# Attention with two heads per step: paired score matmuls on two halves of the array rows, one key tile, statistics for two heads at once

### Which function is being tuned?

```python
def _scores(q, k):
    return jnp.einsum("bqhgd,bkhd->bhgqk", q, k, preferred_element_type=jnp.float32)

def _sink_softmax(score_parts, sink):
    ...
    p = jax.nn.softmax(jnp.concatenate(score_parts + [col], axis=-1), axis=-1)
...
    def block(i):                       # 128 queries; keys: 256 latent (masked by a window) and 256 context
        ...
        s_band = jnp.where(valid, _scores(qb, kb), NEG_INF)
        s_ctx = _scores(qb, kc)
        p_band, p_ctx = _sink_softmax([s_band, s_ctx], sink)
        return _attend([p_band, p_ctx], [vb, vc])
```

### Which lines change?

Steps are now pairs of heads (16 steps m). The even head's scores contract over array rows 0 to 63 and the odd head's over 64 to 127, both with one key tile whose two halves hold the same keys; the zero halves, their memsets and half of the key copies are gone. A step has two maxima, one statistics instruction for both heads and one more for the sink's exponent, two exps and one small exp, two scalings, eight transposes into two banks, two copies, and the values of the pair. Four tiles hold scores and four hold probabilities; the value products use banks 6 and 7. TensorE issues the scores of step m+1, then the values of step m-1, then the transposes of step m.

```diff
@@ -164,8 +164,9 @@
         cnt_i = sb("cnt_i", [P, NE], I32)
         more = sb("more", [P, NE + 4], I32)
         first = sb("first", [P, NE + 4], I32)
-        stat = sb("stat", [P, NX, 4, NH])
-        mx = sb("mx", [P, 2])
+        stat = sb("stat", [P, NX, 5, NH])
+        mx = sb("mx", [P, 4])
+        nsink = sb("nsink", [P, NH])
 
         bank = [es.enter_context(nc.psum_tensor(f"bank{i}", [P, HALF], FP32)) for i in range(8)]
 
@@ -206,13 +207,13 @@
         wo = R[:, 0:8192].rearrange("p (j n) -> p j n", j=KD)
         kd = P1[:, 0:2048].rearrange("p (t k u d) -> p t k u d", t=NT, k=NKV, u=2)
 
-        kT = [w[:, 2048:4096].rearrange("p (k n) -> p k n", k=NKV) for w in (P1, P2)]
+        kT = P1[:, 2048:4096].rearrange("p (k n) -> p k n", k=NKV)
         vv = V[:, 4096:5120].rearrange("p (t n) -> p t n", t=NT)
         qr = V[:, 5120:7168].rearrange("p (t n) -> p t n", t=NX)
         rt = V[:, 7168:8192]
         qT = E[:, :].rearrange("p (j t) -> p j t", j=KD)
-        Sm = [R[:, 8192 + HALF * i:8192 + HALF * (i + 1)] for i in range(2)]
-        Pm = [R[:, 9216 + HALF * i:9216 + HALF * (i + 1)] for i in range(2)]
+        Sm = [R[:, 8192 + HALF * i:8192 + HALF * (i + 1)] for i in range(4)]
+        Pm = [P2[:, 2048 + HALF * i:2048 + HALF * (i + 1)] for i in range(4)]
         PT = [R[:, 10240 + HALF * i:10240 + HALF * (i + 1)] for i in range(2)] + [rt[:, HALF * i:HALF * (i + 1)] for i in range(2)]
         mask = R[:, 11264:12288].rearrange("p (b n) -> p b n", b=NX)
         oT = P2[:, 0:2048].rearrange("p (j t) -> p j t", j=KD)
@@ -273,10 +274,9 @@
         comb_done = sem("comb_done")
         qkv_in, wo_in, mask_in = sem("qkv_in"), sem("wo_in"), sem("mask_in")
         proj_ps, v_copied, k_ready, kT_ps, kT_ready = sem("proj_ps"), sem("v_copied"), sem("k_ready"), sem("kT_ps"), sem("kT_ready")
-        kT_zero = sem("kT_zero")
         q_ready, qT_ps, qT_ready = sem("q_ready"), sem("qT_ps"), sem("qT_ready")
         s_ps, s_ready, p_ready, pT_ps, pT_ready, o_ps = (sem(n) for n in ("s_ps", "s_ready", "p_ready", "pT_ps", "pT_ready", "o_ps"))
-        sinkexp, normed, oT_ready = (sem(n) for n in ("sinkexp", "normed", "oT_ready"))
+        normed, oT_ready, stat_order = (sem(n) for n in ("normed", "oT_ready", "stat_order"))
         vec1_in, fin_in = sem("vec1_in"), sem("fin_in")
         out_ready, out_done = sem("out_ready"), sem("out_done")
         dve_order, act_order = sem("dve_order"), sem("act_order")
@@ -575,11 +575,6 @@
                             pool.dma_start(dst, row(src, P)).then_inc(vec1_in, 16)
 
             moe_rows(0)
-            pool.wait_ge(xn_ready, 2 * NT)
-            pool.wait_ge(xT_ps, 2 * NT)
-            nc.gpsimd.memset(kT[0][HD:P, :, :], 0.0).then_inc(kT_zero, 1)
-            pool.wait_ge(proj_ps, 8)
-            nc.gpsimd.memset(kT[1][0:HD, :, :], 0.0).then_inc(kT_zero, 1)
             moe_rows(1)
 
 
@@ -718,43 +713,45 @@
                 nc.scalar.activation(vv[:, t, :], bank[b][:, 256:512], ACT.Copy).then_inc(v_copied, 1)
             for n, (t, b, _) in enumerate(KV_BANKS):
                 act.wait_ge(kT_ps, n + 1)
-                for odd in range(2):
-                    half = slice(HD * odd, HD * (odd + 1))
-                    last = nc.scalar.activation(kT[odd][half, :, t * P:(t + 1) * P], bank[b][half, :].rearrange("p (k t) -> p k t", k=NKV), ACT.Copy)
-                last.then_inc(kT_ready, 1)
+                nc.scalar.activation(kT[:, :, t * P:(t + 1) * P], bank[b][:, :].rearrange("p (k t) -> p k t", k=NKV), ACT.Copy).then_inc(kT_ready, 1)
             for n, (t, h, b, which) in enumerate(Q_BANKS):
                 act.wait_ge(qT_ps, n + 1)
                 nc.scalar.activation(qT[:, 4 * h:4 * h + 4, t * P:(t + 1) * P], bank[b][:, :].rearrange("p (k t) -> p k t", k=4), ACT.Copy).then_inc(qT_ready, 1)
 
-            def probs(n):
-
-                b, h = n // NH, n % NH
-                act.wait_ge(s_ready, n + 1)
-                if n >= 2:
-                    act.wait_ge(pT_ps, n - 1)
-                nc.scalar.activation(Pm[n % 2], Sm[n % 2], ACT.Exp, bias=stat[:, b, 1, h:h + 1],
-                                     accum_out=stat[:, b, 0, h:h + 1]).then_inc(p_ready, 1)
-                nc.scalar.activation(stat[:, b, 2, h:h + 1], stat[:, b, 1, h:h + 1], ACT.Exp, bias=sink_b[:, h:h + 1]).then_inc(sinkexp, 1)
-
-            def probs_T(n):
-                act.wait_ge(pT_ps, n + 1)
-                if n >= 4:
-                    act.wait_ge(o_ps, n // 2 - 1)
-                nc.scalar.activation(PT[n % 4], bank[4 + 2 * (n % 2)][:, :], ACT.Copy).then_inc(pT_ready, 1)
-
-            def mixed(t, h):
-
-                act.wait_ge(o_ps, 8 * t + 4 * (h + 1))
-                nc.scalar.activation(oT[:, 4 * h:4 * h + 4, t * P:(t + 1) * P], bank[4 * t + 2 * h + 1][:, :].rearrange("p (k t) -> p k t", k=4), ACT.Copy).then_inc(oT_ready, 1)
-
-            for n in range(NX * NH):
-                probs(n)
-                if n:
-                    probs_T(n - 1)
-                if n % 8 == 5 and n > 8:
-                    mixed((n - 8) // NH, (n - 8) % NH // 8)
-            probs_T(NX * NH - 1)
-            mixed(NX - 1, 1)
+            def probs(m):
+
+                b, h = 2 * m // NH, 2 * m % NH
+                act.wait_ge(s_ready, m + 1)
+                if m >= 2:
+                    act.wait_ge(pT_ps, m - 1)
+                for hh in range(2):
+                    i = 2 * (m % 2) + hh
+                    nc.scalar.activation(Pm[i], Sm[i], ACT.Exp, bias=stat[:, b, 1, h + hh:h + hh + 1], accum_out=stat[:, b, 0, h + hh:h + hh + 1])
+                nc.scalar.activation(stat[:, b, 2, h:h + 2], stat[:, b, 4, h:h + 2], ACT.Exp).then_inc(p_ready, 1)
+
+            def probs_T(m):
+
+                act.wait_ge(pT_ps, m + 1)
+                if m >= 2:
+                    act.wait_ge(o_ps, m - 1)
+                for hh in range(2):
+                    last = nc.scalar.activation(PT[2 * (m % 2) + hh], bank[4 + hh][:, :], ACT.Copy)
+                last.then_inc(pT_ready, 1)
+
+            def mixed(g):
+
+                t, h = g // 2, g % 2
+                act.wait_ge(o_ps, 4 * (g + 1))
+                nc.scalar.activation(oT[:, 4 * h:4 * h + 4, t * P:(t + 1) * P], bank[6 + g % 2][:, :].rearrange("p (k t) -> p k t", k=4), ACT.Copy).then_inc(oT_ready, 1)
+
+            for m in range(NX * NH // 2):
+                probs(m)
+                if m:
+                    probs_T(m - 1)
+                if m % 4 == 1 and m > 4:
+                    mixed(m // 4 - 1)
+            probs_T(NX * NH // 2 - 1)
+            mixed(3)
             second_norm(1, range(NX), NT)
             moe_act(1)
 
@@ -1003,39 +1000,46 @@
                 pe.wait_ge(q_ready, n + 1)
                 transposes(bank[b], [qr[:, t, (4 * h + i) * P:(4 * h + i + 1) * P] for i in range(4)], qT_ps)
             pe.wait_ge(kT_ready, NT)
-            pe.wait_ge(kT_zero, 2)
             pe.wait_ge(qT_ready, 4)
 
-            def scores(n):
-                b, h = n // NH, n % NH
-                if n >= 2:
-                    pe.wait_ge(s_ready, n - 1)
-                nc.tensor.matmul(bank[2 * (n % 2)][:, :], qT[:, h // 2, b * P:(b + 1) * P], kT[h % 2][:, h // GROUP, :],
-                                 start=True, stop=True).then_inc(s_ps, 1)
+            def scores(m):
+
+                b, pair = 2 * m // NH, m % (NH // 2)
+                if m >= 2:
+                    pe.wait_ge(s_ready, m - 1)
+                for hh in range(2):
+                    rows = slice(HD * hh, HD * (hh + 1))
+                    last = nc.tensor.matmul(bank[2 * (m % 2) + hh][:, :], qT[rows, pair, b * P:(b + 1) * P], kT[rows, 2 * pair // GROUP, :],
+                                            start=True, stop=True)
+                last.then_inc(s_ps, 1)
 
             def values(m):
 
-                b, pair = 2 * m // NH, m % (NH // 2)
-                pe.wait_ge(pT_ready, 2 * m + 2)
+                pair = m % (NH // 2)
+                pe.wait_ge(pT_ready, m + 1)
+                if m % 4 == 0 and m >= 8:
+                    pe.wait_ge(oT_ready, m // 4 - 1)
                 kv = 2 * pair // GROUP
                 for k in range(4):
                     for hh in range(2):
-                        last = nc.tensor.matmul(bank[4 * b + 1 + 2 * (pair // 4)][HD * hh:HD * (hh + 1), (pair % 4) * P:(pair % 4 + 1) * P],
-                                                vv[:, k, kv * HD:(kv + 1) * HD], PT[(2 * m + hh) % 4][:, k * P:(k + 1) * P],
+                        last = nc.tensor.matmul(bank[6 + m // 4 % 2][HD * hh:HD * (hh + 1), (pair % 4) * P:(pair % 4 + 1) * P],
+                                                vv[:, k, kv * HD:(kv + 1) * HD], PT[2 * (m % 2) + hh][:, k * P:(k + 1) * P],
                                                 start=(k == 0), stop=(k == 3))
                 last.then_inc(o_ps, 1)
 
             scores(0)
-            scores(1)
-            for n in range(NX * NH):
```

(64 more changed lines are left out.)

### Where does the old version spend its time?

How to read it: one execution, slowest core, us unless ns; L and a number is a source line. 1 busy time by engine, 2 the same in 40 slices (tenths; PEclk the granted TensorE clock), 3 DMA queues, 4 the chain that set the end, 5 groups by cost and what they waited for, 6 DMA issues and landing times.

```text
span 1237.0 us, 13524 instructions
## 1 busy us (share of the span) xinstructions
PE 923.4 (75%) x3886; PEld 412.4 (33%) x3887; DVE 437.3 (35%) x816; ACT 255.3 (21%) x474; POOL 237.7 (19%) x328
## 2 busy tenths in 40 slices
PE   1797888718962978988897469888927996887760
PEld 1454544303430323323332134454412332222220
DVE  0269999995641101100110053476241010000003
ACT  2122232224120110001011042466120111110002
POOL 3433543342003111211111310000012111111102
PEclk9799989858975989999998779899967999888885
DMA  9956544659365999865999733400385869999954
GB/s 337 429 208 265 225 190 170 255 206 379 147 271 210 338 381 386 317 237 204 374 406 397 291 146 153 204 2 1 137 331 194 317 239 395 397 394 395 406 227 153
DMA packets 51826, 331.26 MB, mean 268 GB/s; under 512 B 7808, under 2 KB 7872, under 8 KB 22592
## 3 DMA queue, kind: packets, MB, share of 16 engines
q1 hardware_dynamic: 33344, 278.41, 56.5%
q0 software_dynamic: 17184, 51.80, 12.1%
q10 hardware_dynamic: 1248, 0.38, 0.1%
HBM read 304.26 MB, written 26.30 MB: 267 GB/s over the span
## 4 chain that ended last, share of the span: by engine, by line
PE 40%; DMA 28%; issue 14%; DVE 11%; ACT 2%; POOL 1%; SPq 1%; DVEq 1%; POOLq 1%; ACTq 0%
DMA W<-in_moe_w_up 22%; PE bank L896 13%; PE bank L860 7%; PE bank L905 6%; PE bank L996 5%; DMA W<-in_conv_w_pw 4%; PE bank L780 3%; DVE P L1105 2%; PE bank L1013 2%; PE bank L830 1%; PE bank L1023 1%; DVE odd_sum L1105 1%; DMA W<-xs_d,slot 1%; DVE W L1329 1%; POOL xs_d L504 1%
## 5 line engine op out<-in xcount | busy, mean ns | idle before, releaser
L896 PE MATMUL bank<-W,P 128*64 128x512 f32 x1280 | 300.6, 628 | 66.4 <-DMA W<-in_moe_w_up 60.9
L896 PEld LDWEIGHTS bank<-W,P 128*64 128x64 f32 x1280 | 98.6, 145 | 263.0 <-issue 194.0
L905 PE MATMUL bank<-W,P 128*64 128x512 f32 x640 | 145.4, 603 | 10.3 <-issue 5.4
L1246 DVE TENSOR_TENSOR P<-P,bank 128x256 f32<-128x256 f32 x32 | 13.5, 421 | 389.3 <-ACT P L678 389.3
L830 PE MATMUL bank<-W 128*128 128x512 f32 x256 | 120.6, 632 | 6.4 <-DMA W<-in_conv_w_pw 6.4
L830 PEld LDWEIGHTS bank<-W 128*128 128x128 f32 x256 | 80.8, 317 | 48.7 <-issue 23.5
L510 POOL DMA_DIRECT2D P<-xs_d x78 | 41.1, 527 | 274.1 <-issue 271.4
L1105 DVE SCALAR_TENSOR_TENSOR odd_sum<-vpad,wdw,odd_sum 128x512 f32<-128x512 f32 x80 | 91.8, 1147 | 0.0
L860 PE MATMUL bank<-W,P 128*128 128x512 f32 x192 | 85.4, 608 | 6.6 <-ACT P L646 5.9
L1105 DVE SCALAR_TENSOR_TENSOR P<-vpad,wdw,P 128x512 f32 x88 | 89.5, 1018 | 0.0
L514 POOL DMA_DIRECT2D xs_d<-E x80 | 42.4, 530 | 219.9 <-ACT E L683 91.4
(11 more groups left out here) (234 smaller groups left out, 831.1 us busy)
## 6 DMA issues: line engine op xcount, KB each, us to landing
W<-in_moe_w_gate SPq DMA_DIRECT2D x32, 2048.0 KB, 10.1
W<-in_moe_w_up SPq DMA_DIRECT2D x32, 2048.0 KB, 14.6
W<-in_moe_w_down SPq DMA_DIRECT2D x32, 2048.0 KB, 21.9
W<-in_w_mod SPq DMA_DIRECT2D x16, 2048.0 KB, 11.5
xs_d<-E POOLq DMA_DIRECT2D x80, 128.0 KB, 6.4
P<-xs_d POOLq DMA_DIRECT2D x78, 128.0 KB, 6.7
W<-in_w_mod SPq DMA_DIRECT2D x8, 1024.0 KB, 20.5
E<-in_w_mod SPq DMA_DIRECT2D x8, 1024.0 KB, 14.0
```

The source lines that it names most:

```text
L896: last = nc.tensor.matmul(bank[s][TILE * fh:TILE * (fh + 1), :].rearrange("p (g f) -> p g f", g=2), XT[xt][:, j, h, :], gu_w[slot][:, :, 4 ...
L905: last = nc.tensor.matmul(bank[2 + s][TILE * nh:TILE * (nh + 1), :], HT[s][:, j, h, :], d_w[slot][:, 2 * h + j, nh * HALF:(nh + 1) * HALF] ...
```

### What were the times without the change?

| | before |
|---|---|
| median of 3 runs | 1236.94 us |
| the runs | 1231.79, 1236.94, 1239.06 us |
| span of the profiled execution | 1237.0 us |
| TensorE matmul busy | 923.4 us (75%) |
| VectorE busy | 437.3 us (35%) |
| ScalarE busy | 255.3 us (21%) |
| first score matmul, first matmul of the output projection | 792.40, 869.96 us |

### What did the forecast say?

No engine full; a serial chain over TensorE and VectorE bounds the attention loop. Fifteen periods add 19 us, filling and draining 3, fewer copies give back 2.4: net about plus 20, 1257 us, range 1244 to 1277.

### What happened to the run time?

Run time went up by 0.79%.

| | before | changed |
|---|---|---|
| median | 1236.94 us (5 runs, 1231.79 to 1239.59) | 1245.98 us (5 runs, 1242.69 to 1249.53) |
| ratio, 95% interval | 1 | 1.0079 [1.0051, 1.0107] |
| span of the profiled execution | 1237.0 us | 1241.3 us |

What follows compares the result with a forecast made beforehand.

Steps and rivals of the forecast that it cites:

- the direction: Sign predicted for the whole kernel's time: slower with chance 0.87, same 0.06, faster 0.07.
- serial chain: Attention loop: transposes, both heads' scores, two maxima, small statistics and two scalings in series, 5.8 us per pair.
- the period: One repeat of the attention loop for two heads: 5.8 us predicted, 1.25 above the 4.56 before.
- the periods: Attention loop: 1.25 us more per pair over fifteen repeats, 19 us added.
- the ends: Start and end of the attention loop: filling and draining by pairs adds 3 us.
- the copies: Ahead of the attention loop: four copies of 0.59 us fewer, giving back 2.4 us.
- The paired scores: Both heads' score matmuls in the loop: three slots of 0.43 plus 0.3 latency, 1.6 us.
- VectorE's part: Loop, scores to scaled: 1.79 us plus 0.7 for a maximum, 0.2 extra step, 0.5 scaling, 3.2 us.
- The clock: TensorE in the loop, busy near 3.1 of 5.8 us: a clock dropping in gaps could add 10 us or more.
- The way to the other side: Loop: scores overlap fully, VectorE's small steps hide, period 4.5 us, saved copies make 1234 us; faster given 0.07.

### Why the direction was right and the size wrong

**The main cause: two heads in every link of a serial chain.** The forecast named it: a pair's scores are issued only one pair ahead, behind the transposes, and VectorE masks the next pair before it scales this one, so that all of these follow each other. The trace of the changed kernel shows exactly these links (eight transposes, both heads' scores, two maxima, two scalings), 5.15 us for two heads against 4.56 before, 8.2 us over fourteen periods. That the order and not the pairs is at fault was shown by one altered line: with the scores issued two pairs ahead the same paired kernel took 1216.5 us against 1233.5 before (ratio 0.9867, interval 0.9848 to 0.9886), with a period of 3.29 us. The changed kernel, with one pair of lookahead, took 1246.0 us against 1236.9 (ratio 1.0079, interval 1.0051 to 1.0107). One pair ahead is the same distance in heads as before, but not in steps, and it is steps that cover the latency.

**The step that failed: the period was forecast at 5.8 us and is 5.15.** Forecast was plus 20 us in all, measured plus 9.0. Two links were too large, 0.7 us a period together; with one repeat fewer the term came down from 19 us to 8.2. Taken as a whole, the forecast's 19 for the periods, plus 3 for the ends, minus 2.4 for the copies, stands against 8.2, minus 0.3 and minus 2.9 in the profiled executions. That is 5.0 us; the lower clock adds 5.6, which makes 10.6 us for the stage, beside 9.0 in the medians.

- *The paired scores, forecast 1.6 us, took 1.18 to the start of VectorE (840.25 to 841.43).* The forecast read the sixteen value matmuls' 1.02 us as nine slots, in which only the second matmul of one head overlaps the first of the other, and so counted three slots of 0.43 for the scores. That reading was wrong already in the kernel before: two value matmuls are under way at 833.9, four at 834.0 and six at 834.12, so they start two by two, in eight slots and some latency. The scores do the same: two matmuls start together at 840.3 and the other two at 840.8, two slots, so two heads cost what one did. With both heads on the same rows the first four matmuls took 1.97 us at the full clock instead of 1.14; with all 128 rows for each head the four took 1.73 us in the steady loop instead of 1.08. The Trainium skill, page "TensorE: Matmul & The Clock Gate", section "Part 3: Packing small matmuls — row/col tiling", says that matmuls on different row groups of the array run concurrently. By that rule two heads take the time of one; the trace agrees, with 1.14 against 1.97 us.
- *VectorE's part, forecast 3.2 us, took 2.95 (841.43 to 844.38).* It was 1.79 for one head; the second maximum adds 0.62 and not 0.7 (its start follows the first by 0.62, for a busy time of 0.69), the second scaling 0.39 and not 0.5 (0.88 for two against 0.49 for one), the further statistics step 0.19, and the other small steps are 0.04 shorter together.

**Fourteen repeats, not fifteen, and the ends.** The forecast had fifteen periods, and 3 us for filling and draining by pairs. Outside fourteen equal periods the changed kernel has one last step of 3.36 us, the kernel before a first one of 3.34 and a last one of 1.68: 1.7 us less. The first transposes came 0.4 us later after the first scores, and the end took 0.9 us longer, so the ends sum to minus 0.3. But the 0.4 flatters the change: the kernel before ran its first four score matmuls at clock 0.50, in 3.77 us, where four in series at clock 1.00 take 1.97 (both heads on the same rows). At one clock the filling would be some 1.8 us dearer still, an estimate from these two figures, and then filling and draining cost about 3 us as forecast.

**The copies: right.** Forecast 2.4 us given back; the loop begins 2.9 us sooner after the last projection matmul, as four copies take 2.07 us where eight of half the partitions took 4.85.

**The clock: named as a risk, and it came.** The forecast was that a clock dropping in TensorE's gaps could add 10 us or more; its sum had nothing for it. In the profiled execution the granted clock fell in the first period, in two later ones and at the start of the output projection: 3.9 + 1.7 us. It is the second part of the loss, and one profiled execution shows it, so its share in the median is less sure than the period's. As a rival for the main cause it falls: even at clock 1.00 a period is longer than before. The range, 1244 to 1277, held the time of 1246.0, and that is partly luck: the terms of the sum, as measured, come to 5.0 us, near 1242 and outside the range, and only the lower clock, which the sum left out, brought the time into it. The middle was too high because the period was.

**The way to the other side.** The forecast's opposite case was a period of 4.5 us, with the scores of both heads fully overlapped and VectorE's small steps hidden. The scores are fully overlapped, and yet the period is 5.15, since transposes (1.02 to the start of the scores), scores (1.18) and VectorE's 2.95 are in series all the same.

### What carries over to other kernels?

When steps are merged, keep the lookahead in steps and not in items: if the next step's producer is queued behind this step's consumer, the period is the sum of all links, however cheap each was made; look for two engines that wait for each other in every period (here 2.26 and 1.79 us). Row pairing of two 64-row contractions is real: two take the time of one, and without it (128 rows for each head) a pair took 5.80 us instead of 5.15 in the same serial order. The order cost more than the pairing gave; with the scores two pairs ahead the same change turned from 9 us slower to 16 us faster. How much of that gain is the pairing's was not measured: no run has two pairs of lookahead without it. A contraction over half of the array that runs alone saves nothing per matmul, and can cost the clock.

### What did the runs show of the hardware beyond that?

Scores over 64 rows, one head at a time, with nothing else altered, held TensorE at clock 0.50 (1.2 GHz) until about 812 us, though it was busy 5.00 us of 5; with 128 rows, half of them zero, the clock was back at 1.00 at about 797 us. The 64-row form took 1244.6 us against 1236.7 (ratio 1.0064, interval 1.0040 to 1.0089). With both heads on the same 64 rows in the paired kernel the clock stayed at 0.50 for the whole loop and the kernel took 1295.1 us. So in the kernel before the rows of zeros, useless as arithmetic, went with a clock that came back some 15 us earlier; the runs show this effect, not its mechanism. The Trainium skill, page "TensorE: Matmul & The Clock Gate", section "Terms", describes the gate as following how busy TensorE is. Here the measurement decides where the two differ: TensorE was busy 5.00 us of 5 and the clock stayed at 0.50. Why the paired kernel with zero halves (128 rows, one pair of lookahead, 1272.6 us) ran at a clock between 0.56 and 1.00, by stretches of 5 us, is open.

At clock 1.00 one head's scores took 1.07 us in the chain with 64 rows as with 128: here rows left out saved no time by themselves.
